# The last group of a down-projection split 320 and 256 tokens instead of 288 and 288

### Which function is being tuned?

```python
gate, val = jnp.split(c, 2, axis=-1)
y = (jax.nn.gelu(gate) * val) @ lp['w_down']          # 5632 -> 2048
return h + rmsnorm(y, lp['g_post_ffn']), k, vb, new_hist, va

def rmsnorm(x, g):                                     # over the 2048 features of a token
    y = xf * lax.rsqrt(jnp.mean(xf * xf, axis=-1, keepdims=True) + EPS)
```

### Which lines change?

The third group runs for 320 tokens and the fourth for 256. Everything per half of the tokens (evacuation, squares, their sums, root, reciprocal, normalization, stores) takes the same columns. The number of matmuls, of units and of other instructions stays as it was.

```diff
+SPLIT = 320
 DN_GROUPS = ((0, 4, None), (4, 7, None), (7, 11, 0), (7, 11, 1))
+def part(half):
+    return (slice(0, SPLIT), slice(SPLIT, T))[half]
+def width(half):
+    return (SPLIT, T - SPLIT)[half]
...
-            sp.dma_start(y_out[:, k:k + 2, TH * half:TH * (half + 1)], y[:, k:k + 2, TH * half:TH * (half + 1)]
-                         ).then_inc(y_stored, 16)
+            sp.dma_start(y_out[:, k:k + 2, part(half)], y[:, k:k + 2, part(half)]).then_inc(y_stored, 16)
...
+        def last_root(half, bank_, n):
+            act.wait_ge(ssq_mm, n)
+            sc.activation(R[:, part(half)], pb[:, bank_, 0:width(half)], ACT.Sqrt, scale=1.0 / D, bias=EPS
+                          ).then_inc(sq_root, 1)
...
-            cols = slice(TH * half, TH * (half + 1))     # y_square, add_squares, y_two
+            cols = part(half)
...
-                ym, out = y[:, m, TH * half:TH * (half + 1)], pb[:, 2 * (m % 4) + half, 0:TH]
+                ym, out = y[:, m, part(half)], pb[:, 2 * (m % 4) + half, 0:width(half)]
...
+        def last_recip(half, n):
+            dve.wait_ge(sq_root, n)
+            v.reciprocal(R[:, part(half)], R[:, part(half)]).then_inc(R_ready, 1)
+            dve.wait_ge(R_ready, n)
...
-                        te.matmul(pb[:, b_ + n, 0:TH], whk, gh_[:, k, n * TH:(n + 1) * TH],
-                                  start=r == r0 and kk == 0, stop=False)
+                        cols = slice(n * TH, (n + 1) * TH) if half is None else part(half)
+                        out = pb[:, b_ + n, 0:TH if half is None else width(half)]
+                        te.matmul(out, whk, gh_[:, k, cols], start=r == r0 and kk == 0, stop=False)
...
-                half_sums(0, (y_acc, 2 * KD - 1, accl[:, 0:TH]), (y_sq, 2 * KD, sql[:, 1, 0:TH]))
-        half_sums(2, (y_acc, 3 * KD - 2, accl[:, TH:T]), (y_sq, 3 * KD, sql[:, 1, TH:T]))
+                half_sums(0, (y_acc, 2 * KD - 1, accl[:, part(0)]), (y_sq, 2 * KD, sql[:, 1, part(0)]))
+        half_sums(2, (y_acc, 3 * KD - 2, accl[:, part(1)]), (y_sq, 3 * KD, sql[:, 1, part(1)]))
```

More of the change, by code:

```diff
@@ L1175, in _ @@
                 if half and mm == 0:
-                    root(0, 0, 6)
+                    last_root(0, 0, 6)
                 for k in range(2 * mm, 2 * mm + 2):
                     y_square(half, k)
-        root(1, 2, 7)
+        last_root(1, 2, 7)
     @block.gpsimd
@@ L1811, in add_squares @@
         def add_squares(half, k):
-            cols = slice(TH * half, TH * (half + 1))
+            cols = part(half)
             dve.wait_ge(y_sq, KD + KD * half + k + 1)
@@ L1862, in _ @@
                 if half and m == 2:
-                    recip(0, 6)
+                    last_recip(0, 6)
                 if half and 3 <= m < 11:
                     y_two(0, 2 * (m - 3))
-        recip(1, 7)
+        last_recip(1, 7)
         for k in range(0, KD, 2):
@@ L2096, in half_sums @@
                 pe.wait_ge(landed, count)
-                m = te.matmul(pb[:, bank_, 0:TH], ones[:], tile, start=p_ == 0, stop=p_ == len(parts) - 1)
+                m = te.matmul(pb[:, bank_, 0:tile.shape[-1]], ones[:], tile, start=p_ == 0, stop=p_ == len(parts) - 1)
             m.then_inc(ssq_mm, 1)
@@ L2224, in down_op @@
                     for n in range(2) if half is None else (half,):
-                        te.matmul(pb[:, b_ + n, 0:TH], whk, gh_[:, k, n * TH:(n + 1) * TH],
-                                  start=r == r0 and kk == 0, stop=False)
-                        te.matmul(pb[:, b_ + n, 0:TH], whk, gl_[:, k, n * TH:(n + 1) * TH], start=False, stop=False)
-                        m = te.matmul(pb[:, b_ + n, 0:TH], wlk, gh_[:, k, n * TH:(n + 1) * TH],
-                                      start=False, stop=r == r1 - 1 and kk == GRP - 1)
+                        cols = slice(n * TH, (n + 1) * TH) if half is None else part(half)
+                        out = pb[:, b_ + n, 0:TH if half is None else width(half)]
+                        te.matmul(out, whk, gh_[:, k, cols], start=r == r0 and kk == 0, stop=False)
+                        te.matmul(out, whk, gl_[:, k, cols], start=False, stop=False)
+                        m = te.matmul(out, wlk, gh_[:, k, cols], start=False, stop=r == r1 - 1 and kk == GRP - 1)
                 if r == r1 - 1 and a == 0:
```

### What does the profiler show before the change?

The page is one execution under the profiler, slowest core; times in us unless marked ns, Lnnn a source line. Parts: engine busy times, 40 slices in busy tenths (PEclk is TensorE's granted clock), DMA queues, the critical chain, the costliest instruction groups (busy, mean ns, idle before and its releaser), DMA issues.

```text
span 2606.3 us, 50602 instructions
## 1 busy us (share of the span) xinstructions
PE 2534.0 (97%) x20120; PEld 2434.9 (93%) x20120; DVE 1462.9 (56%) x2100; ACT 1015.1 (39%) x1478; POOL 731.3 (28%) x547
## 2 busy tenths in 40 slices
PE   8999999999999999899999999999999999999997
PEld 7999977777779998899999999999999999999997
DVE  5000144554445478988888888888888202131347
ACT  5211134444335455444444444444444222222342
POOL 3433322122216400111111111111111433335774
PEclk9999999999999999999999999999999999999998
DMA  4333599999996563233333333333334342424654
GB/s 169 123 103 124 162 337 357 371 370 367 368 340 237 183 198 110 93 111 104 111 111 111 105 108 103 106 110 108 111 111 147 135 137 86 156 81 132 224 155 153
DMA packets 147370, 445.07 MB, mean 171 GB/s; under 512 B 17216, under 2 KB 39232, under 8 KB 145536
## 3 DMA queue, kind: packets, MB, share of 16 engines
q1 hardware_dynamic: 130608, 413.26, 46.9%
q10 hardware_dynamic: 15024, 24.70, 2.6%
q0 software_dynamic: 1568, 4.72, 0.5%
HBM read 406.05 MB, written 36.33 MB: 170 GB/s over the span
## 4 chain that ended last, share of the span: by engine, by line
PE 88%; DVE 5%; issue 3%; DMA 2%; ACT 1%; POOL 1%; SPq 1%; ACTq 1%; DVEq 0%; POOLq 0%
PE pb L2199 12%; PE pb L2201 12%; PE pb L2200 12%; PE pb L2225 7%; PE pb L2228 7%; PE pb L2227 7%; PE pb L413 5%; PE pb L415 5%; PE pb L414 5%; PE pb L2113 3%; PE pb L2115 3%; PE pb L2114 3%; PE pb L1993 2%; PE pb L1928 1%; DMA ua<-in_wstream 1%
## 5 line engine op out<-in xcount | busy, mean ns | idle before, releaser
L2199 PE MATMUL pb<-reg,uh 128*128 128x288 f32 x2408 | 713.5, 296 | 12.6 <-DVE u L1695 4.6
L2201 PE MATMUL pb<-reg,ul 128*128 128x288 f32 x2408 | 712.3, 296 | 0.0
L2200 PE MATMUL pb<-reg,uh 128*128 128x288 f32 x2408 | 708.5, 294 | 0.0
L1044 ACT ACTIVATE uh<-ua 128x1024 fp32r<-128x1024 f32 x301 | 317.8, 1057 | 436.5 <-PE pb L2201 203.8
L2199 PEld LDWEIGHTS pb<-reg,uh 128*128 128x128 f32 x2408 | 453.1, 188 | 14.4 <-issue 9.5
L2200 PEld LDWEIGHTS pb<-reg,uh 128*128 128x128 f32 x2408 | 455.8, 189 | 0.0
L2201 PEld LDWEIGHTS pb<-reg,ul 128*128 128x128 f32 x2408 | 454.1, 189 | 0.0
L1645 DVE TENSOR_TENSOR ul<-ua,uh 128x1024 fp32r<-128x1024 f32 x301 | 367.2, 1220 | 103.9 <-ACT uh L1044 103.7
L413 PE MATMUL pb<-xh,wh 128*128 128x288 f32 x1280 | 386.9, 302 | 13.5 <-DVE xl L1289 10.2
L414 PE MATMUL pb<-xl,wh 128*128 128x288 f32 x1280 | 379.1, 296 | 0.0
L415 PE MATMUL pb<-xh,wl 128*128 128x288 f32 x1280 | 378.0, 295 | 0.0
(11 more groups left out here) (254 smaller groups left out, 4379.8 us busy)
## 6 DMA issues: line engine op xcount, KB each, us to landing
ua<-in_wstream SPq DMA_DIRECT2D x292, 512.0 KB, 3.7
pg<-in_kpages SPq DMA_DIRECT2D x128, 512.0 KB, 5.9
pg<-in_vpages SPq DMA_DIRECT2D x128, 512.0 KB, 6.3
wraw<-in_wstream SPq DMA_DIRECT2D x82, 512.0 KB, 3.6
wraw<-in_wstream ACTq DMA_DIRECT2D x32, 512.0 KB, 6.6
wmore<-in_wstream SPq DMA_DIRECT2D x30, 512.0 KB, 3.9
g_d<-gv SPq DMA_DIRECT2D x44, 288.0 KB, 2.1
xh<-g_d SPq DMA_DIRECT2D x8, 1152.0 KB, 10.8
```

Of the source, the lines that this page charges most:

```text
L1044: sc.activation(uh[q % SLOTS][:], ua[src][:], ACT.Copy).then_inc(u_hi, 1)
L2199: te.matmul(out, whk, xhk, start=opens and k == 0, stop=False, skip_group_check=again)
L2200: te.matmul(out, whk, xlk, start=False, stop=False, skip_group_check=again)
L2201: m = te.matmul(out, wlk, xhk, start=False, stop=k == HK - 1, skip_group_check=again)
```

### How fast was the old version?

| | value |
|---|---|
| time before, median of 3 runs | 2606.56 us (2605.97 to 2606.62) |
| span of the profiled execution | 2606.3 us |
| TensorE matmul busy | 2534.0 us, 97% of the span |
| VectorE busy | 1462.9 us, 56% |
| ScalarE busy | 1015.1 us, 39% |
| GpSimd busy | 731.3 us, 28% |
| DMA, mean over the span | 171 GB/s |

### Faster or slower?

Run time stayed within half a per cent, up by 0.26%.

The changed kernel took 2613.97 us (median of 8 runs, 2611.95 to 2616.62) against 2607.13 us for the kernel before in the same measurement: a ratio of 1.0026, with a 95% interval of 1.0016 to 1.0036. It is slower by about 7 us. The profiled execution has a span of 2612.6 us against 2606.3 us, 6.3 us more. The forecast was 2608.0 us, at most 2612.0.

What follows compares the result with a forecast made beforehand. The prediction took TensorE, busy 60.00 of 60 us, to set the pace through both halves. It summed 2606.6 - 1.4 + 0.7 + 2 to 2608.0 us, between 2605.0 and 2612.0.

Steps and rivals of the forecast that it cites:

- the tail: Behind the last matmul, to the end: block pairs and reciprocal shrink with 32 of 288 columns fewer, gaining 1.4 us.
- the handover: Two units into the second half, TensorE's wait for the first half's squares grows by 0.7 us.
- the matmuls: Both halves on TensorE: columns plus a fixed part, 0.147 and 0.120 us, so 768 of each pay nothing.
- the stall: Second half: VectorE, finishing the first half beside GpSimd's splits, frees the last block's bank too late, costing 2 us.
- The forecast's rival: Matmuls: 0.133 us is a floor at 256 columns that 320 exceed, 10 us, 2617 us; 14% together with longer stalls.

### Why was the prediction wrong?

**The main cause.** The kernel became 7 us slower because TensorE loses 6.4 us more than before in the second half, waiting for weights. There, VectorE finishes the first half's tokens while GpSimd makes the low parts of the weights (a split), and an operation of VectorE with two inputs in SBUF that takes 0.41 to 0.55 us alone takes 2.3 to 2.7 us when a split is under way. A round of four splits with VectorE's two pairs of blocks takes 13.15 us, and VectorE is busy in all of it. With 288 tokens TensorE used four units in 12.8 us and the round took 13.0 us, a lag that a small stock of split units covered; with 256 TensorE would need four units every 11.52 us. With the finishing work moved behind the second half, that half's last 30 units took 86.7 us instead of 93.0. With the longer units in the second half (256 tokens first, 320 second) the waits were gone too, and the kernel took 2608.96 us.

The forecast's four terms were -1.4 us for the tail, +0.7 for the handover, 0 for the matmuls and +2 for the stall; the trace has -1.45, +0.42, +1.2 and +6.4.

**Right: the tail.** The forecast said that the work behind the last matmul shrinks by 1.4 us, scaling with columns less a fixed part. It went from 19.86 to 18.41 us, 1.45 us.

**Right, if smaller: the handover.** The forecast let TensorE's wait for the first half's squares grow by 0.7 us, since the two units that hide it become 0.64 us shorter. The gap grew by 0.42 us.

**Mis-sized: the matmuls.** The forecast held that columns plus a fixed part make 320 and 256 cost what 288 and 288 did. The rule holds for 320 (0.1467 us), for 256 (0.1200 us) and for 288 in the fourth group (0.133 us), but the third group's matmuls had taken 0.1317 us before, averaged over the group. That makes 1.2 us more, not zero. The forecast took the fourth group's 0.133 us for both, though the third group's lay in the same trace. With 256 tokens first and 320 second the matmuls cost 1.4 us more likewise. The forecast's rival, that 0.133 us is a floor which 256 columns do not go below, did not show: a matmul took 0.1200 us, and the short ones gave their 10 us back where TensorE had data.

**The step that failed: the stall.** The forecast saw that VectorE's operations swell beside GpSimd and that a shorter unit leaves less room, and it put 2 us on it. It looked at one route: VectorE empties the bank of the last block some 6 us before it is needed, and that slack is used up when the units pass 9 us sooner and VectorE starts only 2 us sooner. That counts VectorE's lateness once, at the last block, and leaves out the weights, which have a route of their own. There the kernel before had almost no slack: a split that began at 2544.86 us ended at 2547.59 us, and TensorE took its unit up at 2548.05 us, 0.46 us later. One round before that it was 0.66 us and one round after it 0.29 us, so each round lost 0.2 us.

```profile
2548.05 0.29 PE L2225 MATMUL pb<-xl,uh 128*128 128x288 f32 x1
```

So the loss is to be worked out from the round and not from the slack at one bank: 13.15 less 11.52 us is 1.6 us in each of four rounds, some 6.5 us, against 6.4 us measured; the forecast had 2. The trace before already spoke against a round of 11.52 us, since VectorE was busy for 11.67 us in one of 13.00 us, and the change makes its finishing work wider.

**Not the cause: ScalarE's queue.** In the trace the waits look like a matter of order, since ScalarE waits up to 4.2 us to square a late block ahead of the next high parts. With that square moved two high parts later, the waits for low parts (5.1 us) turned into waits for banks (4.5 us), the round took 13.19 us, and the kernel 2613.51 us against 2613.97. A third engine's order did not shorten a round that VectorE fills.

The Trainium skill has this rule: in the page "SBUF — State Buffer", section "Who interferes with whom", an operation of VectorE with two inputs in SBUF and one of GpSimd that reads SBUF share a port pair, and the one that starts second is blocked until the first has finished. The trace agrees: operations with two SBUF inputs take 0.41 to 0.55 us with GpSimd idle and 2.3 to 2.7 us beside a split, the addition that takes one input from PSUM stays at 0.41 us, and the reciprocal of 320 columns, with one SBUF input, takes 2.15 us beside a split in the changed kernel and 2.15 us with GpSimd idle in the kernel with 256 tokens first. Which of two came first cannot always be read from the recorded starts: the addition at 2540.86 us took 0.41 us, 0.16 us after a split's start, and that split took 2.82 us instead of 2.40, so there GpSimd seems to have been the one that waited.

### What carries over to other kernels?

An engine that is busy for 60.00 of 60 us hides how near the others are; before its work is cut, compare the period of the round that feeds it with its own, here 13.0 us against 12.8, and read how busy each feeding engine is in such a round, here VectorE for 11.67 us where 11.52 us were to be all. Where two engines block each other, add up their times for a round and do not look for slack at one buffer; the sum is an upper estimate, here 9.5 us of splits and 4.6 us of VectorE's operations by their times alone, 14 us, against 13.15 us measured. When work is split unevenly, put the shorter part where nothing else has to be done beside it: here the second half carries the finishing work of the first, and making it the longer one removed the stall. It still gained nothing: that kernel took 2608.96 us against 2606.47 us for equal halves, for 1.4 us more in the matmuls and 1.5 us more behind them.

### What did the runs show of the hardware?

While both had work in hand, VectorE got one blocked operation through per split, and GpSimd paid little for it: four splits took 10.65 us beside four such operations, against 9.50 us with VectorE's finishing work moved away. VectorE was hit far harder: 10.2 us for four operations that took 1.9 us when GpSimd paused.

Matmuls of 288 columns took 0.1317 us over the third group and 0.1333 us over the fourth, at the same granted clock of 1.00, with the same operands but for the token columns and the banks. Which of the two makes the difference was not tried and stays open.
